# One visit per attention slot, and B's two attention maps mixed before they are transposed

## The chip, the core and the metric

One core of a Trainium2 chip runs the whole program; nothing is shared with another core. The metric is device time of one execution in microseconds. "PE" is TensorE, "ACT" ScalarE, "DVE" VectorE, "POOL" GpSimd, "SP" SyncE. PE matmuls write to PSUM, from where ACT and DVE read.

## The reference

The program is a two-layer encoder trunk, 512 tokens, width 1024, everything in float32. In a layer the normed input goes through one wide projection that feeds four token mixers and four gates:

```python
h = rms_norm(x, norm1_g)
(a_q, a_k, a_v, b_q, b_k, b_v, c_qkv, d_cq, d_ckv, d_kr, gates) = jnp.split(h @ w_in, ...)
oa = windowed_gqa(...)            # A: 8 heads, |i-j| <= 128, a sink logit
ob = differential_attention(...)  # B: 4 heads, two maps each, all keys
oc = dilated_attention(...)       # C: three patterns (C0, C1, C2), 8 heads each
od = latent_attention(...)        # D: 8 heads, all keys
for i, o in enumerate((oa, ob, oc, od)):
    merged = merged + jax.nn.sigmoid(gates_i) * (o @ w_branch[i])
x = x + merged @ w_o
u = depthwise_conv(rms_norm(x, norm2_g) @ ffn_w_up, ffn_conv_w, ffn_conv_b)
return x + (jax.nn.silu(g) * up) @ ffn_w_down
```

For B, which the change rewrites, the mixing of the maps comes before the values:

```python
a = jax.nn.softmax(sc, axis=-1)
a = a[:, 0] - lam[None, :, None, None] * a[:, 1]
return jnp.einsum('bhqs,bshv->bqhv', a.astype(v.dtype), v)
```

## The kernel before

**Dense work.** Weights (about 100 MB a layer) stream from HBM in tiles of 512 KB. SP issues their DMAs into two `raw` buffers; ACT copies a tile rounded to fp32r (`wh`, L776), DVE forms the rest (`wl`, L1139). `tile_split` of one tile lets SP reload its buffer. A product is three fp32r matmuls (L452 to L454) for each of two chunks, so six of 512 columns make one dense *step* (one of four PSUM banks `PJ` and one weight tile), and a tile is four steps. `ORDER` lists the blocks by their steps: C0q to C2v, kv, cq, gate2a, dq, br2a, gate2b, dk, br2b, Aq, then a "pause" of 52 steps without dense work, Bq, Bk, Bv, the gates and branch products 3, 0 and 1, o0, o1, then the feed-forward part.

**Streams.** On each engine `together` merges three or four generators (dense, turns, attentions, splits): each yields the step at which its next piece is due, and the smallest goes first. So the order of instructions on every engine is fixed in the program; semaphores only make them wait. ACT and DVE pieces have due times of their own, a little after PE's.

**Attention.** A unit is 128 query tokens of one head (one map of a head in B): 32 units in C0, D, A and B, 8 in C1 and C2. `WINDOW` gives each mixer a range of steps, and `slots` divides it into n + 4 slots of equal pace. A unit passes these stations:

- scores S (L655) into the one bank `S1`; DVE adds the bias and takes the row minimum (L1573 to L1588); ACT takes the exponential into `probs`, two buffers (L1019);
- transpositions T (L503) of `probs` into the one bank `TA`; ACT copies the first half (L1027), then DVE the second (L1563), to `probsT`;
- values V (L665) from `probsT` into the one bank `O1`; after the last head of a token tile (in B after every four units) DVE scales it out (L1608 and L1610; in B `out_b`, L1618 to L1628, six dependent operations).

In slot s PE does S of unit s at the slot's start, V of unit s - 2 a third of a slot later, T of unit s - 1 two thirds later, with dense steps in between where any are due. In D and A each finished token tile is transposed as well (T at slots 11, 19, 27, 35; ACT L934, DVE L1464), at the slot's start. D's window is 54 steps with the pause in it, A's 48, C0's 47, B's 47. The other transpositions ("turns", bank `TD`) of normed queries, keys and latents have due times of their own.

**B before.** Each of the 32 maps is transposed and multiplied with the values on its own; `out_b` mixes four products on DVE: 1/sum, lambda, then a product or a fused sum for each.

**Layer start.** ACT: eight squares of x, three weight splits, parameter copies (L1063, L1065), then the norm's outputs. DVE: `normalise`, three splits, parameter copy (L1646), gains, the norm's outputs. PE transposes the normed x (L539) once the parameter bank is free. After gate3a ACT issues the next layer's 15 parameter DMAs in one go (L874).

Of the kernel before, what the change touches and what calls it, by code (L numbers as in the profile page):

```python
# [21 lines left out]
P = 128  # L22
# [84 lines left out]
class Own:  # L107
# [13 lines left out]
    nt_dve=16, ta_ready=152, ta_act=152, ta_dve=152, s_ready=144, s_biased=144, p_ready=144, o_ready=144, o_out=28,  # L121
    gains_in=1, ssum=16, lam_dot=1, lam_exp=1, c_diff=1, c_exp=1, merged_sum=24, merged_hi=8, merged_lo=8, conv_mid=44,
    e_ready=22, hidden_val=22, hidden_hi=22, hidden_lo=22, act_step=189, dve_step=501, params_in=16, direct_in=8,
# [15 lines left out]
for name, steps in ORDER:  # L139
# [45 lines left out]
def _build(nc, io, ctx):  # L185
# [47 lines left out]
    stage, sq = in_work(4096, 2048, t=4), in_work(6144, 1024, s=2)  # L233
    qT, kT, vB = in_work(AD, 2048, c=4), in_work(AD + 2048, 2048, c=4), in_work(AD + 4096, 2048, t=4)
# [57 lines left out]
    p_ready = signal("p_ready")  # L292
    o_ready = signal("o_ready")
# [146 lines left out]
    def _(pe):  # L440
# [3 lines left out]
        with layers(pe) as l:  # L444
# [5 lines left out]
            def split3(out, stationary, moving, start, stop):  # L450

                mm(out, stationary[0], moving[0], start=start, stop=False)  # L452
                mm(out, stationary[0], moving[1], start=False, stop=False)  # L453
                return mm(out, stationary[1], moving[0], start=False, stop=stop)  # L454

            def block(name, ntiles, operands, by, chunks=2, cols=512, width=512, first=lambda i, b: None):

                for i in range(ntiles):
                    s = n_tile[0] % 3
                    for b in range(4):  # L460
# [9 lines left out]
                        first(i, b)  # L470
                        for c in range(chunks):
                            st, mv = operands(b, chunks * i + c, [t[:, c, :] for t in w])
                            last = split3(PJ[b][:, 0:width], st, mv, i == 0 and c == 0, i == ntiles - 1 and c == chunks - 1)
# [25 lines left out]
            def transposed(dst, sources, at=0):  # L499

                for n, src in enumerate(sources, at):
                    k, m = src.shape[0], src.shape[1]
                    last = nc.tensor.transpose(dst[0:m, n * P:n * P + k], src, ident[0:k, 0:k])  # L503
                return last
# [83 lines left out]
            def turn(sources, *ready):  # L588

                for handle, count in ready:  # L590
                    pe.wait_ge(handle, count)
                pe.wait_ge(*td_act.at(l, n_turn[0]))
                pe.wait_ge(*td_dve.at(l, n_turn[0]))
                transposed(TD, sources).then_inc(*td_ready.up())
                n_turn[0] += 1

            def turns():
# [3 lines left out]
                def head_turns(begin, sources_of, pace=2.0):  # L601
                    nonlocal n
                    for t in range(4):
                        yield begin + pace * t
                        n += 1
                        turn(sources_of(t), normed.at(l, n))
# [9 lines left out]
                for t in range(4):  # L616
                    yield END["cq"] + 14 + 1.5 * t
                    turn([oC[:, 0, t, P * c:P * c + P] for c in range(4)], combined.at(l, t + 1))
                for hb in range(2):
                    for t in range(4):  # L620
                        yield END["dq1"] + 13.2 + 5 * hb + 1.25 * t
                        turn([(stage, stage_b)[hb][:, t, DQK * h:DQK * h + DQK] for h in range(4)], normed.at(l, n + 1))
# [6 lines left out]
                for t in range(4):  # L629
                    yield START["gate0a"] + 10 + 1.25 * t  # L630
                    turn([oB[:, t, P * c:P * c + P] for c in range(4)], sublayer_normed.at(l, t + 1))

            def attention(name, scores_of, values_of, per_out, begun, keys=all_keys, tile_of=None):
# [1049 lines left out]
```

## Time and profile before

| | us |
|---|---|
| median of 3 runs | 3000.47 (3000.18 to 3017.97) |
| the profiled execution | 3004.72 |
| its span | 3002.9 |
| PE matmul busy | 2820.7 (94%) |
| DVE busy | 1566.0 (52%) |
| ACT busy | 1179.0 (39%) |

The mean granted TensorE clock was 0.978 of full speed. A matmul's row shows its latency, and neighbours overlap, so busy time is not a sum of issue times; distances between starts tell the pace. An idle time in brackets stands with what ended it.

### The profile page before, as it was taken

How to read it: one execution, taken by the hardware profiler on the slowest of the kernel's cores; microseconds unless marked ns; L12 is line 12 of the kernel's file. 1: busy time of each engine (PE TensorE's matmuls, PEld its weight loads, DVE VectorE, ACT ScalarE, POOL GpSimd, SP SyncE). 2: the span in 40 equal slices, each digit the busy share in tenths (PEclk: the TensorE clock that was granted, in tenths of full speed). 3: DMA queues.
4: the chain of work that ended last, by engine and by line, in shares of the span. 5: the costliest groups of instructions: out<-in, count | busy, mean ns of one | idle time of the engine just before them, and what ended most of it. 6: DMA issues, size and time to landing. Idle time of an engine off the chain costs nothing.

```text
span 3002.9 us, 44753 instructions
## 1 busy us (share of the span) xinstructions
PE 2820.7 (94%) x13358; PEld 2267.0 (75%) x13358; DVE 1566.0 (52%) x3238; ACT 1179.0 (39%) x2387; POOL 0.6 (0%) x5
## 2 busy tenths in 40 slices
PE   5999989989989998999979999898899899999998
PEld 4889978666667887888868898776666678788887
DVE  5454476444445445555644544764354454465655
ACT  4444444434433234332434444534444332342432
POOL 0000000000000000000000000000000000000000
PEclk9999999889999999999989999999999999999999
DMA  4212222001112332333332122220111123223332
GB/s 152 72 48 72 78 63 85 12 29 41 45 37 78 94 96 78 99 98 99 99 100 64 44 78 79 67 85 1 36 43 50 31 91 98 92 85 98 95 96 91
DMA packets 141819, 217.62 MB, mean 72 GB/s; under 512 B 14777, under 2 KB 69387, under 8 KB 141195
## 3 DMA queue, kind: packets, MB, share of 16 engines
q1 hardware_dynamic: 132521, 200.62, 21.4%
q10 hardware_dynamic: 9058, 14.06, 1.4%
q8 instruction: 118, 1.93, 0.3%
q14 instruction: 122, 1.00, 0.1%
HBM read 206.20 MB, written 8.45 MB: 71 GB/s over the span
## 4 chain that ended last, share of the span: by engine, by line
PE 81%; DVE 9%; ACT 4%; issue 4%; ACTq 1%; DMA 1%; DVEq 0%; SPq 0%
PE bank L452 21%; PE bank L454 20%; PE bank L453 20%; PE bank L665 7%; PE bank L655 6%; PE bank L503 5%; DVE s_work L1563 1%; DVE s_wl L1139 1%; ACT s_wh L776 1%; ACT s_work L1027 1%; DVE s_work L1294 1%; PE bank L539 1%; ACTq L874 1%; DMA s_raw<-in_w_in 0%; ACT s_work L1019 0%
## 5 line engine op out<-in xcount | busy, mean ns | idle before, releaser
L1139 DVE TENSOR_TENSOR s_wl<-s_raw,s_wh 128x1024 fp32r<-128x1024 f32 (+2 forms) x372 | 453.6, 1220 | 526.5 <-ACT s_wh L776 525.9
L776 ACT ACTIVATE s_wh<-s_raw 128x1024 fp32r<-128x1024 f32 (+2 forms) x372 | 392.2, 1055 | 625.1 <-PE bank L454 591.9
L452 PE MATMUL bank<-s_hTh,s_wh 128*128 128x512 f32 x1216 | 486.2, 400 | 4.5 <-DVE s_work L1231 4.5
L454 PE MATMUL bank<-s_hTh,s_wl 128*128 128x512 f32 x1216 | 476.9, 392 | 0.0
L453 PE MATMUL bank<-s_hTl,s_wh 128*128 128x512 f32 x1216 | 476.7, 392 | 0.0
L452 PE MATMUL bank<-s_wh,s_hTh 128*128 128x512 f32 (+1 forms) x1088 | 475.8, 437 | 0.0
L454 PE MATMUL bank<-s_wh,s_hTl 128*128 128x512 f32 (+1 forms) x1088 | 427.0, 392 | 0.0
L453 PE MATMUL bank<-s_wl,s_hTh 128*128 128x512 f32 (+1 forms) x1088 | 426.7, 392 | 0.0
L1019 ACT ACTIVATE s_work<-s_work,s_stat 128x128 f32<-128x128 f32 (+3 forms) x384 | 214.1, 558 | 369.5 <-DVE s_stat L1588 123.0
L1563 DVE COPY s_work<-bank 128x256 f32<-128x256 f32 (+1 forms) x288 | 105.2, 365 | 394.5 <-ACT s_work L1027 391.9
L503 PE MATMUL bank<-s_consts,s_work 128*128 128x128 f32 (+1 forms) x1560 | 250.0, 281 | 47.3 <-DVE s_gTl L1495 14.3
L452 PEld LDWEIGHTS bank<-s_wh,s_hTh 128*128 128x128 f32 x1088 | 252.5, 232 | 47.9 <-issue 24.3
L452 PEld LDWEIGHTS bank<-s_hTh,s_wh 128*128 128x128 f32 x1216 | 230.1, 189 | 67.2 <-issue 16.7
L454 PEld LDWEIGHTS bank<-s_wh,s_hTl 128*128 128x128 f32 x1088 | 252.6, 232 | 27.2
L453 PEld LDWEIGHTS bank<-s_wl,s_hTh 128*128 128x128 f32 x1088 | 256.5, 236 | 20.9 <-issue 0.5
L655 PE MATMUL bank<-s_work 64*128 64x384 f32 (+4 forms) x640 | 267.6, 511 | 1.4 <-DVE s_work L1584 0.9
L454 PEld LDWEIGHTS bank<-s_hTh,s_wl 128*128 128x128 f32 x1216 | 230.1, 189 | 49.3
L453 PEld LDWEIGHTS bank<-s_hTl,s_wh 128*128 128x128 f32 x1216 | 230.3, 189 | 44.5
L503 PEld LDWEIGHTS bank<-s_consts,s_work 128*128 128x128 f32 (+1 forms) x1560 | 193.3, 148 | 89.1 <-DVE s_gTl L1495 17.0
L665 PEld LDWEIGHTS bank<-s_work 128*128 128x128 f32 x1280 | 167.4, 193 | 100.8 <-DVE s_work L1563 48.8
L665 PE MATMUL bank<-s_work 128*128 128x64 f32 (+1 forms) x1280 | 183.1, 280 | 31.4 <-DVE s_work L1563 30.6
L1027 ACT ACTIVATE s_work<-bank 128x256 f32<-128x256 f32 (+1 forms) x288 | 102.8, 357 | 201.0 <-PE bank L503 181.0
(166 smaller groups left out, 3199.6 us busy)
## 6 DMA issues: line engine op xcount, KB each, us to landing
s_raw<-in_w_in SPq DMA_DIRECT2D x168, 512.0 KB, 3.4
s_raw<-in_ffn_w_up SPq DMA_DIRECT2D x176, 256.0 KB, 2.9
s_raw<-in_ffn_w_down SPq DMA_DIRECT2D x44, 512.0 KB, 3.7
s_raw<-in_w_branch SPq DMA_DIRECT2D x32, 512.0 KB, 3.6
s_raw<-in_w_o SPq DMA_DIRECT2D x16, 512.0 KB, 3.6
x_keep<-s_work ACTq DMA_DIRECT2D x2, 2048.0 KB, 7.5
s_raw<-in_w_in SPq DMA_DIRECT2D x16, 256.0 KB, 2.9
s_work<-x_keep ACTq DMA_DIRECT2D x2, 2048.0 KB, 8.2
```

The source lines that it names most:

```text
L452: mm(out, stationary[0], moving[0], start=start, stop=False)
L453: mm(out, stationary[0], moving[1], start=False, stop=False)
L454: return mm(out, stationary[1], moving[0], start=False, stop=stop)
L503: last = nc.tensor.transpose(dst[0:m, n * P:n * P + k], src, ident[0:k, 0:k])
L539: last = nc.tensor.transpose(dst[:, t * P:t * P + P], h_sb[:, t, P * c:P * c + P], ident)
L655: last = mm(out, st, mv, start=True, stop=True)
L665: last = mm(out, st, mv, start=start, stop=stop)
L776: a(wh[:, k % 3, 0:n], raw[:, s, 0:n], ACT.Copy).then_inc(*hi_split.up(own))
L1019: a(probs[:, u % 2, x0:x0 + w], scores[:, u % 2, x0:x0 + w], ACT.Exp, scale=-1.0, bias=stat[:, mins, c:c + 1], accum_out=stat[:, sums, c:c ...
L1027: a(probsT[:, u % 2, P * lo:P * mid], src[:, P * lo:P * mid], ACT.Copy).then_inc(*ta_act.up(own))
L1139: v.tensor_tensor(wl[:, k % 3, 0:n], raw[:, k % 2, 0:n], wh[:, k % 3, 0:n].bitcast(F32), ALU.subtract).then_inc(*tile_split.up(own))
L1563: v.tensor_copy(probsT[:, u % 2, P * mid:P * hi], src[:, P * mid:P * hi]).then_inc(*ta_dve.up(own))
```

## The change

- **Order of a slot.** In C0, C1, C2, D and A one visit: T of unit s - 2, V of unit s - 3, S of unit s, with nothing between. A finished tile's transposition comes 0.6 of a slot later. ACT's copy (0.05 of a slot) and DVE's (0.1) now stand ahead of the exponential (0.35) and the bias (0.2) of the same slot.
- **Turns** due within 0.7 step of a slot are put just ahead of its visit (`in_visit`).
- **B** has a stream of its own, `attention_b`: scores every slot; DVE mixes the two maps of a head (p0 + share x p1, share from the two sums and lambda) into `mixed`; one T and one V a pair, in odd and even slots; one scaling a token tile. Its window grows from 47 to 91 steps, and what follows it (B's norm, its turns, the reload of x, `B_NORM`) moves 44 steps later. The signals' counts follow.
- **Layer start.** ACT splits two tiles ahead of the squares, the third inside `norm_out`; DVE splits one ahead of `normalise`, one after the parameter copy, the third inside `norm_out`.
- The order of the six matmuls of a dense step stays.

The core of the diff (lines that begin with # name the place):

```diff
-    D=(START["Aq"] + 14, START["Bq"], 32), A=(START["Bq"], START["gate3a"], 32), B=(START["gate3a"] + 1, START["gate0a"], 32),
+    D=(START["Aq"] + 14, START["Bq"], 32), A=(START["Bq"], START["gate3a"], 32), B=(START["gate3a"] + 1, START["gate1a"] - 4, 32),
 )
+B_NORM = WINDOW["B"][1]
...
+def in_visit(when):
+    for name in WINDOW:
+        for _step, at, _pace in slots(name):
+            if abs(at - when) <= 0.7:
+                return at - 0.01
+    return when
...
+    probs_b, mixed = (probs, in_work(4096, 1024, s=2)), in_work(5120, 1024, s=2)
...
-            def turn(sources, *ready):
+            def turn(when, sources, *ready):
+                yield in_visit(when)
...
 # PE, attention(): C0, C1, C2, D, A
                 for step, at, pace in slots(name):
-                    if tile_of and step >= 11 and (step - 11) % 8 == 0:
-                        yield at
-                        tile = (step - 11) // 8
-                        pe.wait_ge(*o_out.at(l, outs + tile + 1))
+                    yield at
+                    if 2 <= step < n + 2:
+                        u = step - 2
+                        lo, hi, _mid = keys(u)
+                        pe.wait_ge(*p_ready.at(l, first + u + 1))
                         pe.wait_ge(*ta_act.at(l, n_att[0]))
                         pe.wait_ge(*ta_dve.at(l, n_att[0]))
                         n_att[0] += 1
-                        transposed(TA, tile_of(tile)).then_inc(*ta_ready.up())
+                        group[u] = n_att[0]
+                        transposed(TA, [probs[:, u % 2, P * k:P * k + P] for k in range(lo, hi)], ta_ready, at=lo)
+                    if 3 <= step < n + 3:
+                        u = step - 3
+                        pe.wait_ge(*ta_act.at(l, group[u]))
+                        pe.wait_ge(*ta_dve.at(l, group[u]))
+                        if u % per_out == 0:
+                            pe.wait_ge(*o_out.at(l, outs + u // per_out))
+                        for out, st, mv, start, stop in values_of(u, O1, probsT[:, u % 2, :]):
+                            last = mm(out, st, mv, start=start, stop=stop)
+                        last.then_inc(*o_ready.up())
                     if step < n:
-                        yield at
...
                         last.then_inc(*s_ready.up())
-                    if 2 <= step < n + 2:
-                        yield at + pace / 3
...
-                    if 1 <= step < n + 1:
-                        yield at + 2 * pace / 3
...
+                    if tile_of and step >= 11 and (step - 11) % 8 == 0:
+                        yield at + 0.6 * pace
+                        tile = (step - 11) // 8
+                        pe.wait_ge(*o_out.at(l, outs + tile + 1))
...
+                        transposed(TA, tile_of(tile), ta_ready)
...
 # PE, attention_b()
+                for step, at, pace in slots("B"):
+                    yield at
+                    if 3 <= step < n + 3 and step % 2 == 1:
+                        pair = (step - 3) // 2
+                        pe.wait_ge(*b_mixed.at(l, pair + 1))
...
+                        transposed(TA, [mixed[:, pair % 2, P * k:P * k + P] for k in range(4)], ta_ready)
+                    if 4 <= step < n + 4 and step % 2 == 0:
+                        pair = (step - 4) // 2
...
+                        for k in range(4):
+                            last = mm(O1[:, P * h:P * h + P], probsT[:, pair % 2, P * k:P * k + P], vB[:, k, P * h:P * h + P], start=k == 0, stop=k == 3)
+                        last.then_inc(*o_ready.up())
+                    if step < n:
...
+                        for out, st, mv in scores_of(step, S1):
+                            mm(out, st, mv, start=True, stop=True).then_inc(*s_ready.up())
...
 # DVE, attention_b(): the mixing, and the output of a token tile
+                    if 2 <= step < n + 2 and step % 2 == 0:
+                        yield at + 0.02 * pace
...
+                        v.reciprocal(share, stat[:, 8, u + 1:u + 2]).then_inc(*dve_step.up(own))
...
+                        v.scalar_tensor_tensor(share, share, lam[:, h:h + 1], stat[:, 8, u:u + 1], ALU.mult, ALU.mult).then_inc(*dve_step.up(own))
...
+                        v.scalar_tensor_tensor(mixed[:, u // 2 % 2, :], p1, share, p0, ALU.mult, ALU.add).then_inc(*b_mixed.up(own))
...
+                    if step >= 11 and (step - 11) % 8 == 0:
+                        yield at + 0.05 * pace
...
+                        v.reciprocal(inverse, stat[:, 8, 8 * t:8 * t + 8].rearrange("p (h m) -> p m h", m=2)[:, 0, :]).then_inc(*dve_step.up(own))
...
+                        v.tensor_tensor(heads(oB[:, t, :], 4), heads(O1[:, :], 4), over(inverse, P), ALU.mult).then_inc(*o_out.up(own))
...
 # ACT, the layer's start
+            split_next()
+            split_next()
             squares(-8)
-            for _k in range(3):
-                split_next()
...
-            norm_out(ROW["norm1"])
+            norm_out(ROW["norm1"], split_next)
...
 # DVE, the layer's start
+            split_next()
             normalise()
-            for _k in range(3):
-                split_next()
...
             v.tensor_copy(prm[:, NROW + 88:NROW + 176], src[:, 256:344]).then_inc(*td_dve.up(own))
+            split_next()
...
-            norm_out(ROW["norm1"])
+            norm_out(ROW["norm1"], split_next)
```

## Rows read from the trace of the kernel before

**Rows 1.** The page, part 4: chain that ended last, by engine, share of span

```profile
PE 81%; DVE 9%; ACT 4%; issue 4%; ACTq 1%; DMA 1%; DVEq 0%; SPq 0%
```

**Rows 2.** Stages D, B, dense: length; PE, PEld, DVE, ACT, POOL busy; PEclk, DMA, GB/s

```profile
545.00:655.70 110.70, 95.31 (x487) 66.23 (x487) 51.43 (x136) 45.58 (x114) 0.00 (x0) 0.86 0.02 6
795.70:957.70 162.00, 153.26 (x737) 106.81 (x736) 69.02 (x167) 54.87 (x117) 0.00 (x0) 0.97 0.14 45
1000.00:1138.00 138.00, 138.00 (x610) 114.26 (x610) 56.68 (x65) 41.63 (x54) 0.00 (x0) 1.00 0.31 97
```

**Rows 3.** Timeline of PE in B: start us, us, engine line op, what

```profile
890.54 0.39 PE L454 MATMUL bank<-s_hTh,s_wl 128*128 128x512 f32 x1
...
892.92 0.39 PE L454 MATMUL bank<-s_hTh,s_wl 128*128 128x512 f32 x1
...
893.62 0.39 PE L454 MATMUL bank<-s_hTh,s_wl 128*128 128x512 f32 x1
...
895.64 0.40 PE L454 MATMUL bank<-s_hTh,s_wl 128*128 128x512 f32 x1
...
896.33 0.40 PE L454 MATMUL bank<-s_hTh,s_wl 128*128 128x512 f32 x1
...
899.60 0.40 PE L454 MATMUL bank<-s_hTh,s_wl 128*128 128x512 f32 x1
```

**Rows 4.** Timeline of B at the parameter DMAs; last, PE's waits in B

```profile
847.50 0.87 ACTq L874 DMA_DIRECT2D s_rows<-in_norm_g  x2
...
857.43 0.39 ACT L1027 ACTIVATE s_work<-bank 128x256 f32<-128x256 f32 x1 [9.56 <-issue]
...
858.42 2.08 PE L665 MATMUL bank<-s_work 128*128 128x128 f32 x8 [7.46 <-DVE s_work L1563]
...
PE bank L665 <- DVE s_work L1563: 8.5, 2, 7.5
```

**Rows 5.** Timeline of D in the second layer, a plain slot and a tile's end

```profile
2086.51 0.60 PE L503 MATMUL bank<-s_consts,s_work 128*128 128x128 f32 x4
...
2086.96 1.02 PE L655 MATMUL bank<-s_work 96*128 96x512 f32 x2
2087.24 0.39 ACT L1027 ACTIVATE s_work<-bank 128x256 f32<-128x256 f32 x1 [0.21 <-PE bank L503]
2087.75 0.42 DVE L1563 COPY s_work<-bank 128x256 f32<-128x256 f32 x1 [1.58 <-ACT s_work L1027]
...
2088.23 1.10 PE L665 MATMUL bank<-s_early,s_work 128*128 128x64 f32 x8 [0.25 <-DVE s_work L1563]
...
2088.86 0.72 ACT L1019 ACTIVATE s_work<-s_work,s_stat 128x512 f32<-128x512 f32 x1 [1.24 <-DVE s_work L1584]
2089.17 0.61 PE L503 MATMUL bank<-s_consts,s_work 128*128 128x128 f32 x4
...
2089.71 0.69 DVE L1610 TENSOR_TENSOR s_work<-bank,s_stat 128x512 f32<-128x512 f32 x1
...
2094.40 0.60 ACT L934 ACTIVATE s_gTh<-bank 128x512 fp32r<-128x512 f32 x1 [1.38 <-PE bank L503]
...
2095.13 0.69 DVE L1464 SCALAR_TENSOR_TENSOR s_gTl<-bank,s_gTh 128x512 fp32r<-128x512 f32 x1 [1.56 <-ACT s_gTh L934]
...
2099.09 0.61 PE L503 MATMUL bank<-s_consts,s_work 128*128 128x128 f32 x4
```

**Rows 6.** PE's waits in A: waiting <- releaser: us, times, longest

```profile
PE bank L665 <- DVE s_work L1563: 5.3, 9, 1.2
```

**Rows 7.** Timeline at the second layer's start

```profile
1515.09 0.16 DVE L1208 TENSOR_TENSOR s_stat<-s_stat 128x4 f32<-128x4 f32 x1 [2.64 <-issue]
...
1517.88 2.74 DVE L1214 TENSOR_SCALAR s_work<-s_work,s_stat 128x1024 f32<-128x1024 f32 x4 [0.24 <-DVE s_stat L1176]
...
1525.78 1.06 ACT L776 ACTIVATE s_wh<-s_raw 128x1024 fp32r<-128x1024 f32 x1 [10.60 <-DMA s_raw<-in_w_in]
...
1528.70 5.84 PE L539 MATMUL bank<-s_consts,s_work 128*128 128x128 f32 x32 [16.53 <-DVE s_prm L1646]
```

More of the change, by code:

```diff
@@ L470, in block @@
                         first(i, b)
+                        n = 0
                         for c in range(chunks):
-                            st, mv = operands(b, chunks * i + c, [t[:, c, :] for t in w])
-                            last = split3(PJ[b][:, 0:width], st, mv, i == 0 and c == 0, i == ntiles - 1 and c == chunks - 1)
+                            for st, mv in split3(*operands(b, chunks * i + c, [t[:, c, :] for t in w])):
+                                n += 1
+                                last = mm(PJ[b][:, 0:width], st, mv, start=i == 0 and n == 1, stop=i == ntiles - 1 and n == 3 * chunks)
                         if i == ntiles - 1:
@@ L629, in turns @@
                 for t in range(4):
-                    yield START["gate0a"] + 10 + 1.25 * t
-                    turn([oB[:, t, P * c:P * c + P] for c in range(4)], sublayer_normed.at(l, t + 1))
+                    yield from turn(B_NORM + 9 + 1.25 * t, [oB[:, t, P * c:P * c + P] for c in range(4)], sublayer_normed.at(l, t + 1))
             def attention(name, scores_of, values_of, per_out, begun, keys=all_keys, tile_of=None):
@@ L726, in attentions @@
                                      heads_in(57, 72), keys=near_keys, tile_of=out_tiles)
-                yield from attention("B", b_scores, token_values(lambda u, k: vB[:, k, P * (u % 8 // 2):P * (u % 8 // 2) + P], P, 4), 4,
-                                     heads_in(65, 84))
+                yield from attention_b(b_scores, heads_in(65, 84))
             pe.wait_ge(*params_in.at(l, 0))
-            turn([rows[:, n, :] for n in range(3)])
+            together(turn(0, [rows[:, n, :] for n in range(3)]))
             together(dense(), turns(), attentions())
@@ L1003, in attention @@
                 for step, at, pace in slots(name):
-                    if tile_at is not None and step >= 11 and (step - 11) % 8 == 0:
-                        yield at + 0.02 * pace
-                        t = (step - 11) // 8
-                        hi_out(gTh[:, tile_at:tile_at + 4, P * t:P * t + P], att_group(), ta_act)
+                    if 2 <= step < n + 2:
+                        yield at + 0.05 * pace
+                        u = step - 2
+                        lo, _hi, mid = keys(u)
+                        src = att_group()
+                        if first + u >= 2:
+                            act.wait_ge(*o_ready.at(l, first + u - 1))
+                        a(probsT[:, u % 2, P * lo:P * mid], src[:, P * lo:P * mid], ACT.Copy).then_inc(*ta_act.up(own))
                     if step < n:
-                        yield at + 0.2 * pace
+                        yield at + 0.35 * pace
                         u = step
@@ L1563, in attention @@
                         v.tensor_copy(probsT[:, u % 2, P * mid:P * hi], src[:, P * mid:P * hi]).then_inc(*ta_dve.up(own))
+                    if step < n:
+                        yield at + 0.2 * pace
+                        dve.wait_ge(*s_ready.at(l, first + step + 1))
+                        if first + step >= 2:
+                            dve.wait_ge(*p_ready.at(l, first + step - 1))
+                        biased(step, scores[:, step % 2, :])
+                    if 3 <= step < n + 3 and (step - 3) % per_out == per_out - 1:
+                        yield at + 0.45 * pace
+                        dve.wait_ge(*o_ready.at(l, first + step - 2))
+                        out(step - 3)
@@ L1636, in attentions @@
                                      keys=near_keys, tile_at=4)
-                yield from attention("B", biased_b, out_b, 4)
+                yield from attention_b()
+            split_next()
             normalise()
-            for _k in range(3):
-                split_next()
             dve.wait_ge(*params_in.at(l, 0))
```

176 lines of the change are left out of this document (98 added, 78 removed).

## Prediction

> **What bounds the kernel now.** I read the chain that ended last first: four fifths of it is TensorE (PE) [rows 1]. So an edit is worth what it takes from PE's own work or from PE's waits; work of ScalarE (ACT) and VectorE (DVE) counts only where PE waits for it. Next I read busy time by stage [rows 2]. From 1000 to 1138 us there is nothing but dense matmuls: 610 in 138.00 us, 0.2262 us each. That is the price of a dense matmul; its row shows 0.39 us because rows overlap. The B stage (795.7 to 957.7 us) is 48 steps of six dense matmuls, 65.2 us at that price. The other 97 us are attention and waits. The D stage (545 to 655.7 us) stands in the "pause", with no dense work: its 110.7 us are attention work and latency, at a mean clock of 0.86.
>
> **A visit's price.** In the timeline of B I take the start of the last dense matmul before a visit, the start of the third one after it, and subtract three dense matmuls (0.68 us) [rows 3]. The visit at 890.54 holds transpositions and scores (T, S): 2.38 - 0.68 = 1.70 us. The one at 893.62 holds values and transpositions (V, T): 2.02 - 0.68 = 1.34. The one at 896.33 holds S, V and T: 3.27 - 0.68 = 2.59. The differences give V = 2.59 - 1.70 = 0.89, S = 2.59 - 1.34 = 1.25, and T with a visit's overhead 0.45. Two of these visits added (1.70 + 1.34) less one T are 2.59, the same as the one long visit, to a hundredth. So gathering three short visits into one is itself worth next to nothing; I take zero. The order T, V, S has no row. Nearest are the orders above, which agree within 0.02 us per visit. As a bound I let the unseen step from V to S cost 0.1 us more or less, about 80 visits a layer outside B and D: up to 16 us either way.
>
> **1. B's second map leaves PE.** 32 units a layer become 16 pairs: 16 T and 16 V go, 32 S stay. 16 x (0.89 + 0.43) = 21.1 us a layer, two layers: **-42.2 us**. The mixing comes to DVE: two tiny operations and one of 512 columns, about 1.1 us a pair by rows of the same kinds (0.16 to 0.20 and 0.69 us) [rows 5, 7]; out_b's six dependent operations a pair of heads and 16 copies go. DVE is busy 69 of 162 us in B [rows 2], and a pair's T comes one slot after the mixing, so it is hidden; without that cover it would be 16 x 1.1 x 2 = 35 us.
>
> **2. B gets twice the room.** Its slots go from 1.3 to 2.5 dense steps (91 steps over 36 slots). At 847.50 us ACT begins to issue 15 parameter DMAs; its next operation, the copy of a transposed block, starts at 857.43, and PE's V, queued behind it, starts at 858.42 after 7.46 us idle [rows 4]. B's waits for such copies are 8.5 us in all [rows 4]. After the change the burst (due at step 372.3) falls between the exponentials of slots 5 and 6. A slot is then 2.5 x 6 x 0.2262 = 3.4 us of dense plus a visit of 1.7 or 2.14 us, some 5.3 us. The copy held back belongs to slot 7, its V to slot 8: over 10 us after the burst starts, which lasts 9.6. The weight split queued behind it (due 372.4) is wanted at step 380, 7.6 steps or about 15 us later, and is ready after 9.6 + 1.05 + 1.22 = 12 us. So I take the whole wait away: **-17.0 us** for two layers. After the idle the eight V matmuls took 2.08 us [rows 4], half clock; the row of B has a mean clock of 0.97, that is 0.06 x 162 = 10 us at half clock, which can cost 5 us; as part of it passed in the idle stretch I count half of that, 2.3 us a layer: **-4.6 us**. x's reload moves from step 404 to 448, wanted at 512: hidden.
>
> **3. A and C0: values one slot later.** V now follows its T by a slot instead of a third or two thirds of one. A's V waited 5.3 us for copies [rows 6], the second layer alike: **-10.6 us**. But the last V of a token tile is one slot before the first V of the next, with S and its bias between on DVE, and the tile's transposition now stands last before the next slot. I take 0.5 us for each of 6 tile ends: **+3.0 us** (0 to 9). `in_visit` moves turns by at most 0.7 step: 0.
>
> **4. D, where nothing covers a latency** [rows 5]. Today: T at 2086.51, S 0.45 later, ACT's copy at +0.73, DVE's at +1.24, V at +1.72 after 0.25 idle, next T at +2.66. In the new order T, V (0.94), S (1.02) is 2.41 us of PE. But ACT's queue holds a slot's exponential ahead of the next slot's copy. From a slot's start: S at 1.39, its exponential 1.90 later at 3.29, ACT free at 4.01, DVE's copy 0.51 later, and T, wanting the bank, 0.48 after that: 5.00 for two slots, 2.50 each. Saved: 31 x 0.16 = 5.0 us a layer. The price is at the tiles. S and its bias stand ahead of the output on DVE: multiplication at 3.57, V not before 4.40, S at 5.34, the tile's T at 6.36; its ACT copy waits for the exponential (7.24 + 0.72), DVE's for that (+0.73), and the next T comes 0.83 after: 9.52 instead of 5.00, 4.5 us extra. Today the three slots around a tile take 99.09 - 89.17 = 9.92 us, 1.94 above three times 2.66. So 3 x 2.6 = +7.7 a layer. The tail of D overlaps better (copies no longer stand between V and V): -2 (0 to -3). Sum of D: +0.7 a layer, +1.5.
>
> These pauses also cost clock. D's mean clock of 0.86 [rows 2] means 0.28 x 110.7 = 31 us at half clock. I add 2.8 us a layer for longer pauses at tiles: **D +7 us** in all (-10 to +25).
>
> The Trainium skill, "TensorE: Matmul & The Clock Gate", HAM oscillation, says that waits between short bursts of matmuls send the array back to its lower clock each time; the row of D agrees in kind. By that rule alone every tile pause would be paid a second time in clock, which is the second case below.
>
> **5. The layer's start** [rows 7]. Today DVE starts at 1515.09, normalises until 1520.62, then splits two weight tiles; the third tile's DMA waits for the first split, ACT waits 10.60 us for the DMA before it evacuates the parameters, and PE's transpositions begin at 1528.70. Afterwards the first split stands ahead of the normalisation (+1.22 us) and the parameters do not wait for the third: PE begins near 1520.62 + 1.22 + 0.65 = 1522.5, 6.2 us earlier. The other splits now stand before and in DVE's output of the norm, 1.6 us later to the first dense matmul: -4.6. In the first layer two ACT splits (1.05 each) stand ahead of the squares: -3.7. Together **-8.3 us** (-4 to -10).
>
> **Sum**: -42.2 - 17.0 - 4.6 - 10.6 + 3.0 + 7.0 - 8.3 = -72.7 us against the profiled execution's 3004.72 us (span 3002.9), 2932 us. The median of the runs shown is 4.2 us lower, 3000.47, so 2928 us.
>
> **The rivals.**
> - **D's pauses throttle.** Six tile pauses, each with some 7 us at half clock after it, cost about 3.5 us each, and the 0.25 us waits come back as others: +20, 2948 us. For it: 0.86 already. Against it: the second layer's hump at 2089 ran at full clock.
> - **ACT's burst still stalls.** If ACT's queue is a slot later than I place it, or a dense block waits for its split, 5 to 8 us and their clock stay in each layer: +18, 2946 us.
> - **More goes than I count**: DVE orders D's tiles better, C0's small waits end too: -25, 2903 us.
> - **Slower: the row waits as one.** A late exponential now holds T and with it V and S, where before it held T alone. C0 and A have 144 slots in two layers; at 0.5 us each the gain is gone, at 0.8 the time is 3040 us. T wants an exponential two slots old; S to exponential is 1.90 us, the latter 0.72, a slot in A is 1.33 steps of dense work (1.8 us) and a visit near 2 us, so two slots leave over 4 us of spare against queue items of 1.05 and 1.22 us. That speaks against it.
>
> **Chances.** Forecast 0.57 (own range 2910 to 2940), throttled D 0.15, burst 0.10, more 0.12, slower 0.04, other 0.02. The V to S bound and the first four cases give 2892 to 2964 us. A measurement of this kernel tells about 1% from no change: faster by over 1% (below 2970) 0.92, within 1% 0.05, slower 0.03.
>
> **What would show it.** Right: L1563 and its like in B half as many, 128 transpositions and 256 rows of V fewer; no PE idle of 7 us behind the parameter DMAs; D's plain slots at 2.50 us and tile pauses near 2.7 us; PE's norm transpositions 5 to 6 us after DVE's start. Wrong: visits T, V, S above 2.7 us; dense blocks waiting for splits in gate3b; a mean clock of D under 0.8; waits at the head of visits in C0 and A.

## The result, and the profile of the kernel after

| | before | after |
|---|---|---|
| median | 3002.63 (4 runs, 3000.18 to 3017.97) | 2965.68 (4 runs, 2963.02 to 2975.06) |
| ratio, 95% interval | | 0.9872 [0.9832, 0.9912] |
| span of the profiled execution | 3002.9 | 2965.4 |
| mean granted clock | 0.978 | 0.966 |
| PE matmuls | x13358 | x12974 |

The kernel is 37 us faster where 72.7 were forecast: 2965.68 against 2928. That lies just above the range, whose end was 2964. All times are in us. The page of after, busy time and the chain by engine; the chain answers to [rows 1]:

```profile
PE 2799.9 (94%) x12974; PEld 2264.9 (76%) x12974; DVE 1568.4 (53%) x3222; ACT 1160.0 (39%) x2355; POOL 0.6 (0%) x5
...
PE 84%; DVE 8%; issue 4%; ACT 3%; ACTq 1%; DMA 0%; DVEq 0%; SPq 0%
```

384 matmuls are gone, 128 T and 256 of V, as forecast. They should have left a visible hole in PE's busy time. But matmul busy fell by 20.8 us only (2820.7 to 2799.9), as rows of the same kind got longer in D.

I cut both traces at the first matmuls of the same dense blocks:

| stretch | change, two layers | forecast |
|---|---|---|
| layer starts | -9.1 | -8.3 |
| C0 to cq | -8.5 | 0 (bound of 16 either way, with A) |
| D (first dense matmul of Aq to that of Bq) | **+41.4** | +7 |
| A | -7.0 | -7.6 |
| B, gate0, br0, gate1a | -55.1 | -63.8 |

D went from 135.0 to 154.9 us in the first layer and from 127.5 to 148.9 in the second. It explains the miss nearly alone. The windows of after: D in both layers, then B up to 1000 us (length; PE, PEld, DVE, ACT, POOL busy; PEclk, DMA share, GB/s). They answer to [rows 2]:

```profile
537.70:668.30 130.60, 108.34 (x488) 77.58 (x486) 52.12 (x136) 43.01 (x113) 0.00 (x0) 0.74 0.02 6
816.10:1000.00 183.90, 181.83 (x788) 131.03 (x788) 90.89 (x179) 61.37 (x114) 0.00 (x0) 1.00 0.24 76
2007.50:2132.10 124.60, 103.34 (x487) 72.84 (x486) 52.22 (x136) 43.05 (x114) 0.00 (x0) 0.78 0.03 8
```

D's first row stands against 110.70 us at 0.86 before. The counts are equal (x487, x488), DVE and ACT have no more to do, and PE's busy time rose by 13 us: the same matmuls, more of them at half clock. The share at half clock is twice what is missing to 1: 0.52 x 130.6 = 68 us, where it was 31. In the second layer it is 54 us, where it was 10. PE's idle time in these windows rose from 15.4 and 16.9 us to 22.2 and 21.0, its busy time by 13.0 and 16.9: of D's 41 us, 11 are waits and 30 are matmuls that ran longer. B is at full clock.

**A tile's end in D.** PE, ACT and DVE in the second layer around one token tile of after (start, length, engine, line, what, idle before it and its releaser), against [rows 5]:

```profile
2072.61 0.66 PE L515 MATMUL bank<-s_consts,s_work 128*128 128x128 f32 x4
2073.11 1.00 PE L667 MATMUL bank<-s_early,s_work 128*128 128x64 f32 x8
2073.95 1.08 PE L675 MATMUL bank<-s_work 96*128 96x512 f32 x2
2075.32 0.66 PE L515 MATMUL bank<-s_consts,s_work 128*128 128x128 f32 x4 [0.30 <-DVE s_work L1612]
2076.89 1.10 PE L667 MATMUL bank<-s_early,s_work 128*128 128x64 f32 x8 [0.92 <-DVE s_work L1709]
2077.84 1.64 PE L675 MATMUL bank<-s_work 96*128 96x512 f32 x2
2079.26 1.06 PE L515 MATMUL bank<-s_consts,s_work 128*128 128x128 f32 x4
...
2081.20 0.60 ACT L977 ACTIVATE s_gTh<-bank 128x512 fp32r<-128x512 f32 x1
...
2081.93 0.69 DVE L1528 SCALAR_TENSOR_TENSOR s_gTl<-bank,s_gTh 128x512 fp32r<-128x512 f32 x1 [1.61 <-ACT s_gTh L977]
2082.67 1.12 PE L515 MATMUL bank<-s_consts,s_work 128*128 128x128 f32 x4 [2.35 <-DVE s_gTl L1528]
2083.58 1.81 PE L667 MATMUL bank<-s_early,s_work 128*128 128x64 f32 x8
2085.18 2.02 PE L675 MATMUL bank<-s_work 96*128 96x512 f32 x2
```

L515 is T, L667 V, L675 S. V waits 0.92 for the scaling, then the tile's own T goes last, and the next T waits 2.35 for its copies. From the first wait on S takes 1.64, then 2.02 instead of 1.08, T 1.12 instead of 0.66, V 1.81 instead of 1.00: half clock. The granted clock fell at 2078.22, so the wait of 2.35, which begins at 2080.32, did not set the fall off. It is so at five of the six tile ends: the clock falls at or just behind V's wait of 0.92 to 1.35, and the long wait lies inside the stretch at half clock. The slot behind this tile's end is 3.80 long, others are up to 4.27, instead of 2.50. I count a slot from one S to the next. A tile end was 4.50, 2.36 and 3.06 before; now it is 3.89, 7.35 and 3.80, or 4.55, 7.73 and 4.27.

**B.** ACT behind the parameter DMAs of after, then PE's waits in B (in all, times, longest), against [rows 4]:

```profile
836.99 0.87 ACTq L917 DMA_DIRECT2D s_rows<-in_norm_g  x2
...
846.93 1.06 ACT L817 ACTIVATE s_wh<-s_raw 128x1024 fp32r<-128x1024 f32 x1 [9.58 <-issue]
```

```profile
PE bank L718 <- DVE s_stat L1657: 1.1, 1, 1.1
PE bank L710 <- DVE s_work L1651: 1.0, 1, 1.0
```

The burst is as long as before: from its start to ACT's next operation it takes 9.94 us, before 9.93. But what waits behind it is a weight split with time in hand, and no 7.46 us of PE follow.

**The layer's start.** DVE and PE in the second layer of after, against [rows 7]:

```profile
1496.05 1.22 DVE L1201 TENSOR_TENSOR s_wl<-s_raw,s_wh 128x1024 fp32r<-128x1024 f32 x1 [2.44 <-issue]
...
1503.44 5.13 PE L551 MATMUL bank<-s_consts,s_work 128*128 128x128 f32 x24 [10.24 <-DVE s_prm L1727]
```

The transpositions start 7.4 us after DVE's first operation, forecast 7.4 (1515.09 to 1522.5), before 13.6.

### The profile page after: what moved, and what is told of

Read it like the earlier page. It is cut to its first block, busy times and chain, and to the rows that moved or that the text cites. A ratio compares the mean times of both kernels' runs of the same rounds, so it can differ in the third digit from the quotient of the medians.

```text
span 2965.4 us, 43705 instructions
## 1 busy us (share of the span) xinstructions
PE 2799.9 (94%) x12974; PEld 2264.9 (76%) x12974; DVE 1568.4 (53%) x3222; ACT 1160.0 (39%) x2355; POOL 0.6 (0%) x5
## 4 chain that ended last, share of the span: by engine, by line
PE 84%; DVE 8%; issue 4%; ACT 3%; ACTq 1%; DMA 0%; DVEq 0%; SPq 0%
PE bank L485 64%; PE bank L675 6%; PE bank L515 5%; PE bank L667 5%; PE bank L718 2%; DVE s_wl L1201 1%; PE bank L710 1%; ACT s_wh L817 1%; PE bank L551 1%; DVE s_work L1358 1%; DVE s_gTl L1528 1%; ACTq L917 1%; ACT s_gTh L977 0%; DMA s_raw<-in_w_in 0%; DVE s_work L1361 0%
## 5 line engine op out<-in xcount | busy, mean ns | idle before, releaser
L485 PE MATMUL bank<-s_wh,s_hTh 128*128 128x512 f32 (+1 forms) x1088 | 467.0, 429 | 0.0
L515 PEld LDWEIGHTS bank<-s_consts,s_work 128*128 128x128 f32 (+1 forms) x1432 | 185.5, 148 | 175.5 <-DVE s_gTl L1528 38.7
L515 PE MATMUL bank<-s_consts,s_work 128*128 128x128 f32 (+1 forms) x1432 | 238.6, 291 | 74.0 <-DVE s_gTl L1528 30.8
L1066 ACT ACTIVATE s_work<-s_work,s_stat 128x128 f32<-128x128 f32 (+3 forms) x320 | 167.3, 523 | 312.7 <-DVE s_work L1687 143.5
L675 PE MATMUL bank<-s_work 64*128 64x256 f32 (+3 forms) x512 | 212.0, 512 | 2.7 <-DVE s_work L1687 2.7
L1612 DVE COPY s_work<-bank 128x128 f32<-128x128 f32 (+1 forms) x224 | 77.8, 347 | 256.0 <-ACT s_work L1054 147.5
L485 PE MATMUL bank<-s_wh,s_gTh 128*128 128x512 f32 (+1 forms) x432 | 165.9, 384 | 0.0
L485 PE MATMUL bank<-s_wh,s_gTl 128*128 128x512 f32 (+1 forms) x432 | 165.4, 383 | 0.0
L485 PE MATMUL bank<-s_wl,s_gTh 128*128 128x512 f32 (+1 forms) x432 | 165.4, 383 | 0.0
```

What stands on the lines that cost most here:

```text
L485: last = mm(PJ[b][:, 0:width], st, mv, start=i == 0 and n == 1, stop=i == ntiles - 1 and n == 3 * chunks)
L515: last = nc.tensor.transpose(dst[0:m, (at + n) * P:(at + n) * P + k], src, ident[0:k, 0:k])
L675: last = mm(out, st, mv, start=True, stop=True)
L1066: a(probs[:, u % 2, x0:x0 + w], scores[:, u % 2, x0:x0 + w], ACT.Exp, scale=-1.0, bias=stat[:, mins, c:c + 1], accum_out=stat[:, sums, c:c ...
L1612: v.tensor_copy(probsT[:, u % 2, P * mid:P * hi], src[:, P * mid:P * hi]).then_inc(*ta_dve.up(own))
```

## The experiments

All are edits of the changed kernel but for e6, which starts from the kernel before, and e13, which is the changed kernel itself. "D" stands for the two stretches as in the table above, "half clock" for the time at half clock in them. The kernel before had medians of 3004.84 beside e1 to e4, 3011.58 beside e5 and e7 to e9, and 3007.43 beside e6 and e11 to e13; ratios take that out.

### e1: D alone in its old order

```diff
-attention("D", ...)
+attention_old("D", ...)
```

(on PE, ACT and DVE; `attention_old` is the generator of the kernel before)

> The changed kernel with D alone back in the old order of a slot (scores, values, transposition apart, the tile's transposition at the slot's start) on PE, ACT and DVE. From Aq to Bq the changed kernel took 154.9 and 148.9 us against 135.0 and 127.5 before, 41 us more. Theory 1 (the whole shortfall lies in D's own order): these stretches come back within 3 us of before and the time is 2925 us. Theory 2 (the turns pulled to the slots, which stay, slow D): D stays over 10 us a layer above before and the time is 2945 us or more.

Measured: 2919.96, ratio 0.9708 [0.9678, 0.9738]. D is 135.1 and 128.2, half clock 28.3 and 5.9; before it was 135.0 and 127.5. Windows of D in e1:

```profile
537.70:648.40 110.70, 93.37 (x487) 64.89 (x486) 51.25 (x136) 44.79 (x113) 0.00 (x0) 0.87 0.02 6
1986.50:2090.40 103.90, 84.62 (x488) 57.39 (x486) 51.03 (x136) 44.55 (x113) 0.00 (x0) 0.97 0.02 6
```

The first theory of the expectation holds. D's order costs 46 us of the median (2965.68 - 2919.96), and everything else in the change brings 83 to 88 us (by medians and by the ratio). That is more than the forecast without its D term (79.7).

### e2: the tile's transposition ahead of S

```diff
 # PE, D: the block for the finished tile
-    after S, at + 0.6 * pace
+    between V and S of the same visit
 # ACT, DVE, D: its two copies
-    at + 0.7 * pace, at + 0.8 * pace
+    at + 0.15 * pace, ahead of exponential and bias
```

> The changed kernel, but in D the transposition of a finished tile stands between the values and the scores, and ACT's and DVE's copies of it ahead of the same slot's exponential and bias. Theory A (the pause of 2.77 us after the tile's transposition is what hurts D, by itself and by the clock that falls after it): the pause after a tile falls below 1 us, D shortens by 10 to 15 us a layer, and the time is about 2942 us. Theory B (the clock falls for D's matmuls whatever the tiles do): the pause goes, half-clock time stays near 50 us a layer, D shortens by 5 us or less a layer, 2957 us.

Measured: 2942.77, 0.9782 [0.9752, 0.9813], 23 us faster than the changed kernel, as the first theory had it. In its trace, D is 128.3 and 134.9, half clock 11.5 and 29.5; the slots at the second and third tile of each layer are 4.33, 3.09, 2.28, and the wait of 2.35 is now 0.73. PE of e2 at a tile in the second layer:

```profile
2046.65 1.10 PE L667 MATMUL bank<-s_early,s_work 128*128 128x64 f32 x8 [1.26 <-DVE s_work L1725]
2047.59 0.61 PE L515 MATMUL bank<-s_consts,s_work 128*128 128x128 f32 x4
2048.03 1.02 PE L682 MATMUL bank<-s_work 96*128 96x512 f32 x2
2049.79 0.65 PE L515 MATMUL bank<-s_consts,s_work 128*128 128x128 f32 x4 [0.73 <-DVE s_gTl L1539]
```

All rows are at full-clock lengths. The long wait was the position of one transposition, and with it the clock's loss went at four of the six tile ends; at the first of each layer half clock still lasts 3.4 us. V waits 1.26 to 1.35 us at these four tiles, no less than in the changed kernel (0.92 to 1.35), where the clock fell. So V's wait alone doesn't decide. The five runs spread from 2926.78 to 2946.55, and the trace is of the quickest, so this order doesn't hold the clock equally well each time.

### e4: idle time filled with matmuls that nobody needs

```diff
                         transposed(TA, tile_of(tile), ta_ready)
+                        if name == "D" and step < n:
...
+                            for i in range(10):
+                                mm(PJ[0][:, :], hTh[:, 0, 0:P], hTh[:, 1, :], start=True, stop=True)
```

The extra products land in a bank that is overwritten later; the kernel does more work than it needs. The condition `step < n` leaves out D's end, so they stand at three tile ends a layer.

> The changed kernel with ten dense matmuls (512 columns, results overwritten later) added behind each tile's transposition in D, where PE waits 2.77 us; they are 2.3 us of PE work each time, three times a layer and once at D's end. They are extra work and change nothing else. Clock theory (the wait lowers the clock, and half clock costs D more than the wait itself): half-clock time in D falls by half or more, and the time falls by 5 to 15 us to 2951 to 2961 us. Latency theory (the waits themselves are the price): time within 2 us of 2966 us, no less half clock.

Measured: 2946.43, 0.9798 [0.9765, 0.983]. D is 144.4 and 140.6, half clock 37.3 and 24.9. PE of e4 at a tile, second layer:

```profile
2064.72 1.10 PE L667 MATMUL bank<-s_early,s_work 128*128 128x64 f32 x8 [1.34 <-DVE s_work L1714]
2065.66 1.08 PE L675 MATMUL bank<-s_work 96*128 96x512 f32 x2
2066.57 0.60 PE L515 MATMUL bank<-s_consts,s_work 128*128 128x128 f32 x4
2066.93 2.56 PE L689 MATMUL bank<-s_hTh 128*128 128x512 f32 x10
2069.94 0.66 PE L515 MATMUL bank<-s_consts,s_work 128*128 128x128 f32 x4 [0.45 <-DVE s_gTl L1533]
2070.44 1.00 PE L667 MATMUL bank<-s_early,s_work 128*128 128x64 f32 x8
2071.28 1.08 PE L675 MATMUL bank<-s_work 96*128 96x512 f32 x2
```

No latency was shortened here: from V to the next T it is still 5.2 us (5.8 in the changed kernel). Only the idle stretch is full, and the slots behind it are 2.19 and 2.79 instead of 3.6 to 4.3. PE has 60 matmuls more, and the kernel is 17 to 19 us faster (by ratio 22). This parts the clock from the waits: the six waits of about 2.4 us are 14 us, and that time still passes here, but the clock was worth at least as much again. The clock still fell at four of the six tile ends, ahead of the fill; there half clock lasts 3.4 to 6.8 us, where it was 3.4 to 20.5. So the fill shortens the stretch at half clock more than it prevents the fall, and half clock in D went from 121.9 to 62.2 us.

### e8 and e12: the same pair again, with another order

e8 is e2 with DVE's scaling of the tile ahead of the bias; e12 is e8 with eight fill matmuls a tile.

```diff
 # e8, DVE, D
-    out(step - 3) at + 0.45 * pace
+    out(step - 3) at + 0.12 * pace
 # e12, PE, D: ahead of the tile's T; ahead of the T after it
+    for i in range(5):
+        mm(PJ[0][:, :], hTh[:, 0, 0:P], hTh[:, 1, :], start=True, stop=True)
...
+    for i in range(3):
```

> As e2_tile_mid, and in D DVE scales a finished tile out ahead of the same slot's bias, since its values are done before the scores. Theory (the wait of 1.4 us of the next values is DVE's bias standing ahead of the output, as the working of D has it): slots around a tile go from 4.33 and 3.09 us to about 2.7 and 3.1 us, 1.6 us for each of six tile ends, and half-clock time in D falls: 2930 us. Rival (the wait only moves to the bias or the tile's transposition): within 3 us of e2_tile_mid's 2943 us.

> e8_tile_out with dense matmuls put into its two waits at a tile's end in D: five ahead of the tile's transposition (a wait of 1.17 us) and three ahead of the next one (0.73 us). In e8_tile_out the clock fell to half after each of the six tile ends, though the waits sum to no more than in e2_tile_mid. Clock theory (these short waits with nothing between them but short rows set the fall off): at least four of the six falls go, half-clock time in D falls by 20 us or more a layer, and the time is 2935 us although PE has more to do. Other theory (the fall has another cause, the order T, V, S itself): falls stay, 2955 us or more.

Measured: e8 2955.89, 0.9815 [0.9795, 0.9835]; e12 2926.93, 0.9733 [0.9703, 0.9763]. The fill gains 29 us by medians and 25 by ratio, which is the fairer figure, since the two ran beside different runs of the kernel before. e8's D is 146.0 and 149.8 with 54.5 and 61.5 at half clock; e12's is 132.9 and 133.3 with 20.2 and 17.9. Windows of the second layer's D, e8 and then e12:

```profile
2000.70:2126.30 125.60, 109.09 (x488) 77.96 (x486) 51.67 (x136) 42.74 (x114) 0.00 (x0) 0.75 0.02 7
```

```profile
1986.10:2095.10 109.00, 95.41 (x511) 66.29 (x511) 51.38 (x136) 42.73 (x114) 0.00 (x0) 0.92 0.03 7
```

24 matmuls more a layer, and the stage is 16.6 us shorter. In e8 the clock fell behind all six tile ends; in e12 behind none. That is the clock theory of the expectation. And PE's idle time in e8's D is 32 us in both layers together, as in the kernel before: with the same matmuls and the same idle time D is 33 us longer, all of it in matmuls that ran longer. PE of e8 at a tile of the second layer:

```profile
2070.41 1.10 PE L667 MATMUL bank<-s_early,s_work 128*128 128x64 f32 x8 [0.31 <-DVE s_work L1729]
2072.69 0.66 PE L515 MATMUL bank<-s_consts,s_work 128*128 128x128 f32 x4 [1.17 <-DVE s_work L1623]
...
2074.94 1.12 PE L515 MATMUL bank<-s_consts,s_work 128*128 128x128 f32 x4 [0.73 <-DVE s_gTl L1539]
2075.85 1.81 PE L667 MATMUL bank<-s_early,s_work 128*128 128x64 f32 x8
```

My order missed both times of its expectation, 2930 and 2943: e8 is 13 us slower than e2 (by ratio 10). V waits less (0.31 instead of 1.26), but the wait moved to the tile's T (1.17), behind which S stands. The sum is 2.2 us; in e2 it is 2.0 (1.26 + 0.73) and the clock stayed at these tiles. Why one pattern kept it and the other didn't stays open.

### e3 and e9: turns at their own due times

```diff
-                yield in_visit(when)
+                yield when
```

e3 is the changed kernel with this edit, e9 is e8 with it.

> The changed kernel with the turns at their own due times, not pulled ahead of a visit. The first eleven slots of D in the second layer took 44.7 us against 34.7 before. Theory 1 (these slots are slow because a turn and its copies on ACT and DVE stand right ahead of the next transposition): they fall to about 37 us, and the time by 10 us or more to 2955 us. Theory 2 (the order T, V, S with the exponential ahead of the next copy makes them slow whatever the turns do): within 3 us of 2966 us.

> As e8_tile_out, with the turns at their own due times. e3_turns_own gained 9 us on the changed kernel, part of it in D's first slots of the second layer (37.0 against 44.7 us). If that carries over, 5 to 9 us faster than e8_tile_out, 2923 us; if it was clock alone, within 3 us of it.

Measured: e3 2956.63, 0.9825 [0.9792, 0.9858], 9 us below the changed kernel, with overlapping intervals; e9 2947.44, 0.9782 [0.9758, 0.9805], 8.5 us below e8, whose interval begins at 0.9795; here too they overlap. Neither run settles it; both lean the same way. D's first eleven slots hold the turns: 38.8 and 34.7 before, 40.5 and 44.7 after, 39.0 and 37.0 in e3. A turn put ahead of the visit holds all of T, V and S; PE of after in the second layer, where L515 x8 is a turn with T:

```profile
2040.76 1.97 PE L515 MATMUL bank<-s_consts,s_work 128*128 128x128 f32 x8 [1.42 <-DVE s_work L1523]
2042.52 1.81 PE L667 MATMUL bank<-s_early,s_work 128*128 128x64 f32 x8
```

1.42 us of waiting, and half clock behind it. So `in_visit`, costed at 0, seems to cost the kernel some 9 us, most of it in D's pause; these runs don't show the size.

### e5: the old order everywhere but in B

```diff
 # e1, and also
-attention("C0", ...), attention(f"C{j}", ...), attention("A", ...)
+attention_old("C0", ...), attention_old(f"C{j}", ...), attention_old("A", ...)
```

> The old order of a slot in all of C0, C1, C2, D and A; only B's new stream and room, the turns pulled to the slots and the layer's start stay changed. Set beside e1_d_old (2920 us), which has the new order in C0, C1, C2 and A, it prices the new order there. Theory 1 (one visit in place of three saves no PE work, only the values' waits for copies, 5 to 6 us a layer in A and 1 us in C0): slower than e1_d_old by 8 to 15 us, 2932 us. Theory 2 (each visit saved is worth 0.1 us or more of switching): over 20 us slower, 2942 us or more.

Measured: 2944.63, 0.9804 [0.9759, 0.9849], against e1's 0.9708. The new order in C and A is worth 25 us by medians, and 14 by the two profiled spans (2938.2 and 2923.8): some 4 in C0, 5 in C1 and C2, 7 in A, and 2 the other way in D. The sign is shown, the size isn't: four runs spread over 28 us, so they don't choose between the expectation's 8 to 15 and over 20. What goes in A is V's wait; PE's waits in A in e5, then in after, against [rows 6]:

```profile
PE bank L718 <- DVE s_work L1731: 4.6, 7, 1.2
```

```profile
PE bank L515 <- DVE s_gTl L1528: 2.3, 2, 1.6
PE bank L515 <- DVE s_work L1523: 1.1, 1, 1.1
PE bank L667 <- DVE s_work L1709: 0.9, 1, 0.9
```

### e7: B's room taken back

```diff
-    B=(START["gate3a"] + 1, START["gate1a"] - 4, 32),
+    B=(START["gate3a"] + 1, START["gate0a"], 32),
```

> The changed kernel with B's window ending at gate0a as before, so half the room and slots of 1.3 dense steps; the mixing stays. Theory 1 (half of B's gain in stalls is the room: the parameter DMAs on ACT hold the copies back again, and a wait of 5 to 8 us with some clock returns in each layer): 10 to 20 us slower than the changed kernel, 2980 us. Theory 2 (the removed transpositions and values are all of B's gain): within 4 us of 2966 us.

Measured: 2981.49, 0.9921 [0.9898, 0.9944], about 15 us slower than the changed kernel (0.49% by ratio). The interval overlaps the first one of the changed kernel a little, and not that of e13. In the traces the blocks B, gate0, br0 and gate1a take 7.6 us longer than in the changed kernel: they gain 47.5 us on the kernel before instead of 55.1. The trace is of e7's quickest execution, 2964.76, so where the rest of the 15 us is stays open. The first theory holds in sign and about in size. PE's waits in B in e7:

```profile
PE bank L710 <- DVE s_work L1651: 4.6, 1, 4.6
PE bank L515 <- DVE s_work L1588: 1.8, 1, 1.8
PE bank L710 <- DVE s_work L1666: 0.8, 2, 0.4
```

In the old room the pairs still wait 4.6 us for the copy behind ACT's burst. The room is what ends that wait, the pairs alone don't.

### e6 and e13: the layer's start alone, and the changed kernel again

```diff
 # e6, on the kernel before: ACT
+            split_next()
+            split_next()
             squares(-8)
-            for _k in range(3):
-                split_next()
 # DVE: one split ahead of normalise(), one after the parameter copy, one in norm_out
```

> The kernel before with the new order of splits at the layer's start alone. Theory (the parameters no longer wait for the third tile's DMA): the first dense matmul comes 3.7 us earlier in the first layer and 4.6 to 5.5 us in the second, 8 to 9 us in all, 2993 us beside 3002. Rival (the next stage waits for a tile that comes later): under 3 us.

> The changed kernel itself, unaltered, beside the others on one chip: the time to set the three others against. Both theories: 2960 to 2970 us.

Measured: e6 3001.95 in ten runs, 0.998 [0.996, 1.0]; its first dense matmuls come 3.7 and 5.0 us earlier, as in the changed kernel. The trace shows 8.7 us, the median about 6 with an interval from 0 to 12: below what medians settle here. e13 was 2963.57, 0.9861 [0.983, 0.9892]; its D was 143.5 and 154.9, where the first execution had 154.9 and 148.9. All six tile ends lose the clock in both executions. What differs is for how long (3.4 to 20.5 us each), and D as a whole stays long.

### e11: what the others point to

e2, with turns at their own times, five fill matmuls ahead of the V behind a tile and three ahead of the next T:

```diff
+    if name == "D" and step in (11, 19, 27):
+        for i in range(5):
+            mm(PJ[0][:, :], hTh[:, 0, 0:P], hTh[:, 1, :], start=True, stop=True)
...
+    if name == "D" and step in (12, 20, 28):
+        for i in range(3):
```

> e2_tile_mid with the turns at their own due times and five dense matmuls ahead of the first values after a tile (a wait of 1.26 us) and three ahead of the transposition after the tile's (0.73 us). If the clock is what is left to win in D, plain slots stay at 2.49 us and tile ends at 4.3 and 3.1 us at full clock, D takes 120 to 125 us from Aq to Bq, and the time is 2915 us, level with or under e1_d_old (2920 us). If half clock in D's first slots comes from elsewhere, 2930 us.

Measured: 2919.06, 0.9705 [0.9679, 0.973], 44 to 47 us faster than the changed kernel and level with e1. D is 128.7 and 128.9, above the 120 to 125 expected, though the slots at tiles came as expected (4.33 and 3.09). In its four runs it keeps within 5 us (2916.98 to 2921.59), where e2 spread over 20. The second layer's D in e11:

```profile
1978.90:2083.50 104.60, 93.84 (x512) 66.13 (x510) 51.59 (x136) 42.47 (x114) 0.00 (x0) 0.92 0.03 9
```

It still has 16 to 18 us a layer at half clock, 13.7 of them in the first eleven slots, whose cause stays open.

## Why the prediction was half right

**1. B's second map: right.** From gate3a to the end of gate1a the change gave 55.1 us, 6.7 of them waits; the other 48.4 stand against 42.2 + 4.6 forecast. The visits of B with their waits took 95.6 us before and 64.4 after in the first layer. The prices of the working give 16 x (1.70 + 2.14) = 61.4 for the new ones, and waits of 2.1 stand in them. A visit of V and S in B of after, with the dense matmul before it and the third after it, as in [rows 3]:

```profile
872.32 0.39 PE L485 MATMUL bank<-s_hTh,s_wl 128*128 128x512 f32 x1
872.54 1.05 PE L710 MATMUL bank<-s_work 128*128 128x128 f32 x8
873.53 1.12 PE L718 MATMUL bank<-s_work 64*128 64x512 f32 x2
...
875.15 0.39 PE L485 MATMUL bank<-s_hTh,s_wl 128*128 128x512 f32 x1
```

2.83 - 0.68 = 2.15 us, forecast 0.89 + 1.25 = 2.14. The step from V to S, bounded at 0.1 us either way, is worth nothing.

**2. B's room: mostly right.** The 7.46 us stall went, B is at full clock, and the rival "ACT's burst still stalls" did not come. But of the forecast 63.8 us, 55.1 came, and the miss is in the waits: 17.0 us of them were to go in two layers, and in these blocks PE's waits fell from 11.5 and 12.1 us to 8.5 and 8.4, by 6.7. New ones came: 1.1 and 1.0 in B itself, and 2.3 and 1.5 at gate1a, where B's last turns now end. The second layer also had less clock to win back than the first, on which I had counted both (-26.4 against -28.7).

**3. A and C0: right in A, low in C.** A gained 7.0 us where 7.6 were left after tile ends. C gained 8.5, where I had booked nothing and named its small waits only in the rival "more goes"; e5 puts the whole of the new order in C and A at 14 us or more.

**4. D: here it failed, and by its clock term.** The step that failed is the term "2.8 us a layer for longer pauses", in the sum D +7. The latencies were nearly right. A plain slot was forecast at 2.50: the four slots 2.19, 2.79, 2.28, 2.71 have a mean of 2.49. From V at a tile's end to the next full T it took 5.8 us, of which half a microsecond was half clock already; forecast 5.1 (4.40 to 9.52). The tail, from D's last S to Bq, won 2.4 and 0.7 (forecast 2). But a tile's end cost 6.2 to 10.1 us above three plain slots, not 4.5, because it ran at half clock and so did the slot or two behind it. Half clock rose from 41.7 to 121.9 us in both layers together, and PE's busy time in D by 30 us, where the two terms of 2.8 allow 5.6. By e4 and by e12 against e8, filling the pauses gives back 17 to 22 and 25 to 29 us, though no latency is shortened. The prediction's own sign of being wrong, a mean clock of D under 0.8, came: 0.74 and 0.78. The rival "D's pauses throttle" named the mechanism and its place; its price was 20 us where D came out 34 above its term (41.4 - 7.0). For the tiles it was near: the six ends cost 22 us more than 4.5 each. It left out the first eleven slots (+1.7 and +10.0), where a turn in the visit can start a further loss. Its argument against was the hump at 2089, which ran at full clock before, with waits of 0.33, 1.11 and 0.55 us on PE. That was the wrong row to lean on: it was one of six, and in the first layer of the same trace the clock fell at a tile's end with the first two of these waits:

```profile
627.82 1.10 PE L665 MATMUL bank<-s_early,s_work 128*128 128x64 f32 x8 [0.33 <-DVE s_work L1563]
...
630.47 0.81 PE L503 MATMUL bank<-s_consts,s_work 128*128 128x128 f32 x4 [1.11 <-DVE s_work L1563]
631.07 1.92 PE L655 MATMUL bank<-s_work 96*128 96x512 f32 x2
```

S takes 1.92 instead of 1.02. The range's upper end was that rival and the V to S bound of 16, and fell short by 2 us; its lower end of 2892 doesn't follow in the same way, as 2903 - 16 is 2887.

The Trainium skill, "TensorE: Matmul & The Clock Gate", HAM oscillation, tells of a kernel whose waits for DMAs between short bursts of matmuls put the array back to its lower clock at each burst. The traces agree in kind at every tile end of e8; by that rule the pauses would be paid twice, and here they were. They differ in size: the waits of that kernel are given as 3 to 5 us, those of e8 are 0.31, 1.17 and 0.73.

**5. The layer's start: right**, -9.1 against -8.3 in the changed kernel, and -8.7 by the trace of e6 alone. The sign named for it, PE's transpositions 5 to 6 us after DVE's start, didn't fit the working, which gives the 7.4 that came.

**Sum.** -9.1 - 8.5 + 41.4 - 7.0 - 55.1 = -38.3 against the spans' -37.5; the blocks between make up the rest. Terms 1 to 3 and 5 gave 79.7 us of gain, and 79.7 were forecast. That agreement is luck: C's 8.5 us, which I had not booked, made good the 8.7 that B fell short. D took 41.4 back where 7 were allowed.

## What to carry to other kernels

In a stage where no dense work covers latencies, cost a reordering by its pauses on TensorE first: find the waits that it makes between short bursts, and price the slots around and behind them at half clock, not only the waits. The clock can fall at the first of them, and a longer one behind it then goes with a longer stretch at half clock. In this kernel the queue's last place before a pause was the worst for a step with copies behind it; moved ahead of the scores its wait fell from 2.35 to 0.73 us (e2). If a pause can't be moved, matmuls that nobody needs can be the cheaper thing to run: here eight a tile were worth 25 to 29 us (e12 against e8). And look at every place of the kind in a trace: one hump at full clock doesn't speak for the others.

## What was not expected of the hardware

- Waits of 0.92 to 1.35 us with short fp32 work around them stand ahead of the clock's fall to half at five of the six tile ends of D in the changed kernel; the wait of 2.35 us begins only after the fall.
- PE's idle time as a sum doesn't tell the clock: D had 32 us of it with 41.7 us at half clock in the kernel before, and 32 us of it with 116.0 us at half clock in e8, with the same matmuls.
- The clock is not the same from one execution to the next of one kernel. In D of the changed kernel half clock was 68.0 and 53.9 us in one profiled execution, and 43.5 and 68.1 in another. The time follows: the changed kernel's runs were at 2963.0 with a mean clock of 0.968 and at 2975.1 with 0.962, and e7's at 2964.8 with 0.969 and at 2990.5 with 0.958.
- Two patterns of waits, 1.26 + 0.73 (e2, clock kept at the later tile ends) and 0.31 + 1.17 + 0.73 (e8, clock lost), differ by 0.2 us in sum. What parts them isn't known.
- Three fill matmuls and five (128x512, 1.27 and 1.41 us as grouped rows in e12) were enough to keep the clock over these pauses; so the bridge can be short.
